# A hybrid encoder layer: FFN2's weights loaded during attention, and w_down's product two chunks behind gate and up

## Chip, cores and metric

The kernel runs on the 8 cores of one Trainium2 chip. The metric is the device time of one execution, in microseconds, of the slowest core; lower is better. The profile is of one execution, read on its slowest core, core 4.

## What is computed

One layer on a token grid of 1024 x 1024 (tokens x width), all in float32:

```python
for l in range(DEPTH):
    x = x + 0.5 * swiglu(rmsnorm(x, norm_ffn1[l]), w1_gate[l], w1_up[l], w1_down[l])
    h = rmsnorm(x, norm_mix[l])
    proj = h @ w_in[l]
    ...
    x = x + jnp.concatenate([y_ml, y_na], axis=-1) @ w_out[l]
    x = x + 0.5 * swiglu(rmsnorm(x, norm_ffn2[l]), w2_gate[l], w2_up[l], w2_down[l])
    x = rmsnorm(x, norm_final[l])

def swiglu(x, w_gate, w_up, w_down):
    return (jax.nn.silu(x @ w_gate) * (x @ w_up)) @ w_down
```

The inner width of the feed-forward networks is 2816. Between them stand an mLSTM (y_ml) and a neighbourhood attention (y_na), whose outputs go through w_out. The change touches the second feed-forward network, FFN2, and the loads ahead of it.

## The kernel before

Each engine gets one hand-written list of instructions per phase; semaphores tie them together. There are four phases: the first feed-forward network, the projection w_in, the mixers (`mix`, line 1528), and `finish` (line 2181), which holds the end of w_out's product, FFN2 and the last norm. In the last two a core works on its own 128 tokens.

FFN2's 2816 inner columns are cut into 11 chunks of 256. A chunk of gate and up is 128 x 8 x 512 numbers (f_raw), a chunk of w_down 128 x 2 x 1024 (f_down). Products are made from split operands: a rounded high half (ScalarE, an activation with Copy) and the rest as low half (a subtraction), and three matmuls for each block: high by high, high by low and low by high (`split_product`, line 91). So every weight passes through three engines:

- gate and up: DMA into one of four slots of f_raw (`load`, line 2145, order of slots in line 2117); ScalarE rounds each of two halves (f_w_hi, line 2172); VectorE subtracts (f_w_lo, line 2178). Two buffers each.
- w_down: DMA into one of three slots of f_down (line 2152); ScalarE rounds the whole chunk (f_d_hi, line 2256); GpSimd subtracts (f_d_lo, line 2244). Two buffers each.
- activations: SiLU of gate on ScalarE (f_silu, line 2286), times up on VectorE (f_act, line 2328), two transposes on TensorE (line 2379), rounding on ScalarE (f_a_hi, line 2294), subtraction on VectorE (f_a_lo, line 2333). Two buffers each.

TensorE's round c: the first half of gate and up of chunk c (12 matmuls), the transposes of chunk c-1, the second half (12), w_down's product of chunk c-1 (12), which waits for f_a_lo and f_d_lo of c-1. Chunk 10's transposes and product follow the loop.

ScalarE's round c: SiLU of c, the two halves of gate and up of c+2, the rounding of the activations of c (which waits for the transposes of c), the rounding of w_down's chunk c+1. VectorE's round: f_act of c, first half of f_w_lo of c+2, f_a_lo of c, second half of f_w_lo of c+2. GpSimd only subtracts for w_down.

SP (SyncE) issues the loads of FFN2 in one list. Chunk 0 of w_down, chunks 0 to 2 of gate and up and w_out are issued by the mixers' phase (lines 1617 to 1640); chunk 3 of gate and up, chunk 1 of w_down and all others by `finish` (lines 2221 to 2234). A load of gate and up waits until the slot's earlier chunk has been subtracted (`load_weights`), one of w_down likewise (`load_down`).

Of the kernel before, what the change touches and what calls it, by code (L numbers as in the profile page):

```python
# [18 lines left out]
F32 = mybir.dt.float32  # L19
F32R = mybir.dt.float32r  # L20
# [1507 lines left out]
def mix(nc, mem, sh, units, rpb_dram, gn_dram, ident, banks, prefetch):  # L1528
# [17 lines left out]
    mask = mem.at("ml_mask", 203.5, [P, DIRS, P])  # L1546
    hs = mem.at("ml_h", 191.5, [P, MLH, MLD])
    h_squares = mem.at("ml_squares", 193.5, [P, MLH, MLD])
    y_ml = mem.at("y_ml", 199.5, [P, MLH, MLD])
    y_ml_t = mem.at("y_mlT", 201.5, [P, MLH, P])  # L1550
    gn = mem.at("ml_gn", 156.75, [P, MLH, MLD])
# [65 lines left out]
    def sync(sp):  # L1617
# [492 lines left out]
class Prefetch:  # L2110
# [5 lines left out]

    SLOT = (0, 1, 2, 0, 3, 1, 2, 0, 3, 1, 2)

    def __init__(self, mem, w_out, w_gate, w_up, w_down, norm_gain):
# [61 lines left out]
def finish(nc, mem, x, mixed_in, weights, final_gain, out_dram, stored, ident, banks):  # L2181
# [6 lines left out]
    junk = mem.at("f_junk", 207, [P, D])  # L2188
    silu, act_tile = mem.at("f_silu", 155.5, [P, 2 * P]), mem.at("f_act", 156.5, [P, 2 * P])
    w_hi, w_lo, w_ready = weights.w_hi, weights.w_lo, weights.w_ready  # L2190
    d_hi = [mem.at(f"f_d_hi{i}", at, [P, 2, D], F32R) for i, at in enumerate((23, 71))]
    d_lo = [mem.at(f"f_d_lo{i}", at + 8, [P, 2, D], F32R) for i, at in enumerate((23, 71))]
    a_hi, a_lo = mem.at("f_a_hi", 151.5, [P, 2, 2, P], F32R), mem.at("f_a_lo", 153.5, [P, 2, 2, P], F32R)
    g_all = mem.at("final_g", 19, [P, D])
# [25 lines left out]

    def sync(sp):
        for name in mixed_in.y_ready:
            sp.wait_ge(*name)
        sp.dma_start(g_all[:], final_gain.rearrange("o d -> (o d)").partition_broadcast(P)).then_inc(final_loaded, 16)
        load_weights(sp, 3)
        sp.wait_ge(mixed, HALVES)
        weights.load_down(sp, 1)
        weights.load(sp, 4)
        weights.load_down(sp, 2)
        for c in range(5, COUNT):  # L2230
            load_weights(sp, c)
            load_down(sp, c - 2)
        load_down(sp, COUNT - 2)
        load_down(sp, COUNT - 1)
        for half in range(HALVES):
            cols = slice(half * BANK, (half + 1) * BANK)
            sp.wait_ge(result_ready, half + 1)
            sp.dma_start(out_dram[:, cols], result[:, cols]).then_inc(stored, 16)
        sp.wait_ge(stored, 16 * HALVES)

    def gpsimd(pool):
        for c in range(COUNT):
            pool.wait_ge(d_high, c + 1)
            pool.tensor_tensor(d_lo[c % 2][:], weights.down[c % RING][:], d_hi[c % 2][:].bitcast(F32), ALU.subtract)\  # L2244
                .then_inc(d_ready, 1)

    def scalar(act):
# [34 lines left out]
        for c in range(COUNT):  # L2282
# [8 lines left out]
            act.wait_ge(act_turned, c + 1)  # L2291
            if c >= 2:
                act.wait_ge(down_done, c - 1)
            act.activation(a_hi[:, c % 2], act_bank(c)[:, 0:2 * P].rearrange("p (f t) -> p f t", t=P), ACT.Copy).then_inc(a_high, 1)
            if c + 1 < COUNT:
                high_down(c + 1)
        statistic(1, junk)

    def vector(dve):
# [24 lines left out]
        for c in range(COUNT):  # L2324
# [24 lines left out]
    def tensor(pe):  # L2349
# [159 lines left out]
```

## Time and profile before

| what | us |
|---|---|
| runs, median of 3 | 1017.42 |
| runs, lowest and highest | 1014.37, 1141.74 |
| the profiled execution | 1009.88 |
| its span, slowest core (core 4) | 1008.1 |
| spans of the eight cores | 1000.8 to 1008.1 |
| TensorE busy in the span | 974.9 (97%) |
| VectorE busy | 704.6 (70%) |
| ScalarE busy | 438.7 (44%) |
| GpSimd busy | 380.4 (38%) |

The span runs from the first to the last instruction of a core; the execution's own time is a little longer. A busy share is a mean over stages that are limited by different things, and TensorE's matmuls overlap in the records (a matmul of 128x512 is shown with 0.39 us, and the next one starts earlier), so the distance between starts tells more than the busy time. PE is TensorE, PEld its loading of weights, DVE VectorE, ACT ScalarE, POOL GpSimd, SP SyncE.

### The profile page before, as it was taken

The page shows a single profiled execution, that of the slowest core. Times are in us where ns is not written, and L with a number is a line of the kernel's source. Part 1 is how long each engine was busy: PE and PEld are TensorE (multiplying, and loading weights), DVE is VectorE, ACT ScalarE, POOL GpSimd, SP SyncE. Part 2 cuts the span into 40 slices and gives each one's busy share as a digit, 9 for nine tenths or more (in the row PEclk, how much of TensorE's full clock was granted, in tenths as well). Part 3 has the DMA queues.
Part 4 walks back from the last instruction along what each step waited for, and adds up shares of the span by engine and source line. Part 5 has one row for each costly group of instructions (what it writes and reads, how often), then busy time and mean ns, then how long its engine had stood idle before and what let it go on. Part 6 is the DMA issues. An engine that isn't in the chain of part 4 may idle for free.

```text
span 1008.1 us, 11987 instructions; the slowest of 8 cores (1000.8 to 1008.1 us)
## 1 busy us (share of the span) xinstructions
PE 974.9 (97%) x4461; PEld 796.3 (79%) x4461; DVE 704.6 (70%) x901; ACT 438.7 (44%) x654; POOL 380.4 (38%) x203
## 2 busy tenths in 40 slices
PE   5999999999999999999999999999999999999986
PEld 5888888888888888887788888888778788767774
DVE  5896876766766766737887657772679666659875
ACT  6752544244244234233343433652344613677663
POOL 0227666736736636404645214300000051016543
PEclk9999999999999999999999999999999999999999
DMA  8203353332332332189973336003322776679980
GB/s 250 85 1 116 103 157 95 115 105 94 115 104 95 115 104 96 73 256 312 305 218 124 95 96 184 12 1 105 87 56 75 152 151 220 198 235 304 295 271 21
DMA packets 99931, 141.03 MB, mean 140 GB/s; under 512 B 20801, under 2 KB 69122, under 8 KB 98466
## 3 DMA queue, kind: packets, MB, share of 16 engines
q1 hardware_dynamic: 90658, 122.80, 40.8%
q10 hardware_dynamic: 9024, 17.30, 5.5%
q8 instruction: 36, 0.59, 0.2%
q14 instruction: 21, 0.17, 0.1%
q0 software_dynamic: 192, 0.16, 0.1%
HBM read 119.44 MB, written 20.81 MB: 139 GB/s over the span
## 4 chain that ended last, share of the span: by engine, by line
PE 77%; DVE 7%; DMA 6%; issue 4%; ACT 4%; POOL 2%; SPq 1%; POOLq 0%; DVEq 0%; ACTq 0%
PE bank L93 23%; PE bank L95 23%; PE bank L94 23%; DMA f_down<-w_down 3%; DMA down<-w_down 2%; DVE conv_sum L1360 1%; PE bank L2025 1%; DVE f_w_lo L2178 1%; POOL f_d_lo L2244 1%; ACT f_w_hi L2172 1%; DMA a_x<-x 1%; DVE w_lo L1084 1%; PE bank L1505 1%; PE bank L594 1%; PE bank L1470 1%
## 5 line engine op out<-in xcount | busy, mean ns | idle before, releaser
L93 PE MATMUL bank<-b_hi,a_w_hi 128*128 128x512 f32 x560 | 217.8, 389 | 0.0
L94 PE MATMUL bank<-b_lo,a_w_hi 128*128 128x512 f32 x560 | 217.8, 389 | 0.0
L95 PE MATMUL bank<-b_hi,a_w_lo 128*128 128x512 f32 x560 | 217.8, 389 | 0.0
L93 PE MATMUL bank<-down_hi,act_hi 128*128 128x512 f32 x308 | 120.2, 390 | 3.1 <-DVE down_lo L828 2.8
L95 PEld LDWEIGHTS bank<-b_hi,a_w_lo 128*128 128x128 f32 x560 | 105.1, 188 | 21.9
L94 PEld LDWEIGHTS bank<-b_lo,a_w_hi 128*128 128x128 f32 x560 | 105.1, 188 | 21.8
L93 PEld LDWEIGHTS bank<-b_hi,a_w_hi 128*128 128x128 f32 x560 | 105.1, 188 | 21.7
L95 PE MATMUL bank<-down_hi,act_lo 128*128 128x512 f32 x308 | 119.9, 389 | 0.0
L94 PE MATMUL bank<-down_lo,act_hi 128*128 128x512 f32 x308 | 119.9, 389 | 0.0
L803 POOL TENSOR_TENSOR down_sum<-down,down 128x1024 f32<-128x1024 f32 (+1 forms) x30 | 74.5, 2485 | 106.6 <-DVE down_lo L828 96.1
L351 POOL TENSOR_TENSOR a_w_sum<-raw_up 128x512 f32<-128x512 f32 x50 | 72.1, 1452 | 110.7 <-PE bank L95 51.0
L351 POOL TENSOR_TENSOR a_w_sum<-raw_gate 128x512 f32<-128x512 f32 x50 | 76.8, 1555 | 85.9 <-DMA raw_gate<-w_gate 60.0
L291 DVE TENSOR_TENSOR a_w_lo<-a_w_sum,a_w_hi 128x512 fp32r<-128x512 f32 x100 | 100.8, 1009 | 2.0 <-ACT a_w_hi L284 2.0
L2244 POOL TENSOR_TENSOR f_d_lo<-f_down,f_d_hi 128x2048 fp32r<-128x2048 f32 x11 | 56.2, 5112 | 107.8 <-ACT f_d_hi L2256 107.8
L2178 DVE TENSOR_TENSOR f_w_lo<-f_raw,f_w_hi 128x2048 fp32r<-128x2048 f32 (+1 forms) x24 | 79.2, 3303 | 10.3 <-ACT f_w_hi L2172 10.2
L538 DVE TENSOR_TENSOR up_acc<-up_acc,bank 128x512 f32<-128x512 f32 x80 | 53.1, 684 | 47.0 <-PE bank L95 26.3
L429 ACT ACTIVATE up_acc<-bank 128x512 f32<-128x512 f32 x40 | 22.9, 598 | 129.8 <-PE bank L95 95.9
L93 PEld LDWEIGHTS bank<-down_hi,act_hi 128*128 128x128 f32 x308 | 57.8, 188 | 17.3 <-issue 4.7
L824 DVE TENSOR_TENSOR act_lo<-raw_act,act_hi 128x1024 fp32r<-128x1024 f32 (+1 forms) x41 | 64.8, 1582 | 9.1 <-ACT act_hi L812 9.1
L538 DVE TENSOR_TENSOR gate_acc<-gate_acc,bank 128x512 f32<-128x512 f32 x80 | 53.0, 683 | 25.9 <-PE bank L95 15.9
L95 PEld LDWEIGHTS bank<-down_hi,act_lo 128*128 128x128 f32 x308 | 57.8, 188 | 12.2
L94 PEld LDWEIGHTS bank<-down_lo,act_hi 128*128 128x128 f32 x308 | 57.8, 188 | 11.6
(293 smaller groups left out, 1848.1 us busy)
## 6 DMA issues: line engine op xcount, KB each, us to landing
raw_act<-act_scratch ACTq DMA_DIRECT2D x30, 512.0 KB, 5.2
act_scratch<-act_sums SPq DMA_DIRECT2D x11, 1280.0 KB, 4.5
proj_raw<-w_in SPq DMA_DIRECT2D x48, 256.0 KB, 6.5
raw_up<-w_up SPq DMA_DIRECT2D x11, 1024.0 KB, 7.6
f_down<-w_down SPq DMA_DIRECT2D x11, 1024.0 KB, 15.0
f_raw<-w_gate SPq DMA_DIRECT2D x11, 1024.0 KB, 13.0
f_raw<-w_up SPq DMA_DIRECT2D x11, 1024.0 KB, 15.4
raw_gate<-w_gate SPq DMA_DIRECT2D x10, 1024.0 KB, 6.2
```

The costliest lines, as they stand in the source:

```text
L93: pe.matmul(out, w_hi, r_hi, start=first, stop=False)
L94: pe.matmul(out, w_hi, r_lo, start=False, stop=False)
L95: return pe.matmul(out, w_lo, r_hi, start=False, stop=last)
L291: dve.tensor_tensor(w_lo[m][:, n], source, w_hi[m][:, n].bitcast(F32), ALU.subtract).then_inc(w_ready[m], 1)
L351: pool.tensor_tensor(w_sum[m][:, n], raw_block(m, left), raw_block(m, right), ALU.add if sign > 0 else ALU.subtract).then_inc(w_summed, 1)
L429: act.activation(acc[m][:, block[0], block[1]], banks[PLACE[s, n] % 8][:], ACT.Copy, scale=float(sign))\
L538: dve.tensor_tensor(part, part, banks[PLACE[s, n] % 8][:], ALU.add if sign > 0 else ALU.subtract)\
L594: return pe.transpose(turn_place(half, kd)[:, j * P:(j + 1) * P], x[:, 4 * half + j, kd * P:(kd + 1) * P], ident[:])
L803: pool.tensor_tensor(self.b_sum[rank % self.RING_SUM][:, 0:width], first, second, ALU.add if sign > 0 else ALU.subtract).then_inc(self.sum ...
L824: dve.tensor_tensor(self.a_lo[i][:, 0:width], source, self.a_hi[i][:, 0:width].bitcast(F32), ALU.subtract).then_inc(self.a_ready, 1)
L2178: dve.tensor_tensor(lo, raw, hi.bitcast(F32), ALU.subtract).then_inc(self.w_ready, 1)
L2244: pool.tensor_tensor(d_lo[c % 2][:], weights.down[c % RING][:], d_hi[c % 2][:].bitcast(F32), ALU.subtract)\
```

## The change

1. Loads. The mixers' phase now also issues chunk 3 of gate and up, once the attention's bias has been prepared, and chunks 1 and 2 of w_down, once the last maximum of the attention loop has been taken. Slots of f_raw go round in order (c % 4). `finish` starts with chunk 4 of gate and up, ahead of its wait for the mixers' outputs, and issues w_down's chunk c-2 ahead of gate and up's chunk c. For this, tiles are moved in memory: two of f_down's slots to where the attention's bias was, the second f_w_hi to a part of w_out's place, four of the mLSTM's tiles away from slot 3.
2. TensorE. A round is now all of gate and up of c, w_down's product of c-2, the transposes of c-1. After the loop follow the transposes of chunk 10 and the products of chunks 9 and 10.
3. ScalarE. The rounding of w_down's chunk c, no longer of c+1, stands behind the rounding of the activations of c; chunk 10 follows chunk 9 directly.
4. Buffers. The activations' high and low halves have three buffers instead of two; w_down's chunk 10 has a third buffer of its own.

```diff
@@ mix: sync
+        sp.wait_ge(bias_ready, PAIRS)
+        prefetch.load(sp, 3)
+        sp.wait_ge(n_max, 2 * STEPS)
+        for c in range(1, 3):
+            prefetch.load_down(sp, c)
@@ Prefetch
-    SLOT = (0, 1, 2, 0, 3, 1, 2, 0, 3, 1, 2)
+    SLOT = tuple(c % 4 for c in range(COUNT))
-        self.down = [mem.at(f"f_down{i}", at, [P, 2, D]) for i, at in enumerate((211, 87, 95))]
-        self.w_hi = [mem.at(f"f_w_hi{i}", at, [P, KD, BANK], F32R) for i, at in enumerate((103, 39))]
+        self.down = [mem.at(f"f_down{i}", at, [P, 2, D]) for i, at in enumerate((211, 39, 47))]
+        self.w_hi = [mem.at(f"f_w_hi{i}", at, [P, KD, BANK], F32R) for i, at in enumerate((103, 87))]
@@ finish: tiles
-    d_hi = [mem.at(f"f_d_hi{i}", at, [P, 2, D], F32R) for i, at in enumerate((23, 71))]
+    d_hi = [mem.at(f"f_d_hi{i}", at, [P, 2, D], F32R) for i, at in enumerate((23, 71, 191))]
+    d_slot = lambda c: 2 if c == COUNT - 1 else c % 2
@@ finish: sync
+        load_weights(sp, 4)
         for name in mixed_in.y_ready:
             sp.wait_ge(*name)
         sp.dma_start(g_all[:], final_gain.rearrange("o d -> (o d)").partition_broadcast(P)).then_inc(final_loaded, 16)
-        load_weights(sp, 3)
-        sp.wait_ge(mixed, HALVES)
-        weights.load_down(sp, 1)
-        weights.load(sp, 4)
-        weights.load_down(sp, 2)
         for c in range(5, COUNT):
+            load_down(sp, c - 2)
             load_weights(sp, c)
-            load_down(sp, c - 2)
@@ finish: scalar, high_down
-            if c >= 2:
+            if 2 <= c < COUNT - 1:
                 act.wait_ge(down_done, c - 1)
-            act.activation(d_hi[c % 2][:], weights.down[c % RING][:], ACT.Copy).then_inc(d_high, 1)
+            act.activation(d_hi[d_slot(c)][:], weights.down[c % RING][:], ACT.Copy).then_inc(d_high, 1)
@@ finish: scalar, round c
             act.wait_ge(act_turned, c + 1)
-            if c >= 2:
-                act.wait_ge(down_done, c - 1)
-            act.activation(a_hi[:, c % 2], act_bank(c)[:, 0:2 * P].rearrange("p (f t) -> p f t", t=P), ACT.Copy).then_inc(a_high, 1)
-            if c + 1 < COUNT:
-                high_down(c + 1)
+            if c >= 3:
+                act.wait_ge(down_done, c - 2)
+            act.activation(a_hi[:, c % 3], act_bank(c)[:, 0:2 * P].rearrange("p (f t) -> p f t", t=P), ACT.Copy).then_inc(a_high, 1)
+            if 0 < c < COUNT - 1:
+                high_down(c)
+            if c == COUNT - 2:
+                high_down(COUNT - 1)
@@ finish: tensor, round c
-            gate_up(c, range(QK))
-            if c:
-                turn(c - 1)
-            gate_up(c, range(QK, KD)).then_inc(done, 1)
-            if c:
-                down(c - 1)
+            gate_up(c, range(KD)).then_inc(done, 1)
+            if c >= 2:
+                down(c - 2)
+            if c:
+                turn(c - 1)
         turn(COUNT - 1)
+        down(COUNT - 2)
         down(COUNT - 1)
```

ScalarE at the start of FFN2, before. The names end in the buffer's number: f_down_197 holds w_down's chunk 1, f_down_198 chunk 2; f_raw_194 chunk 2 of gate and up.

```order
L2286 ACTIVATE f_silu<-bank,f_rstd 128x256
L2172 ACTIVATE f_w_hi_199<-f_raw_194 128x2048 x2
L2294 ACTIVATE f_a_hi<-bank 128x256
L2256 ACTIVATE f_d_hi_243<-f_down_197 128x2048
L2286 ACTIVATE f_silu<-bank,f_rstd 128x256
```

The same place now: chunk 1 of w_down is rounded behind the second f_a_hi instead of the first.

```order
L2288 ACTIVATE f_silu<-bank,f_rstd 128x256
L2177 ACTIVATE f_w_hi_199<-f_raw_194 128x2048 x2
L2296 ACTIVATE f_a_hi<-bank 128x256
L2288 ACTIVATE f_silu<-bank,f_rstd 128x256
L2177 ACTIVATE f_w_hi_200<-f_raw_195 128x2048 x2
L2296 ACTIVATE f_a_hi<-bank 128x256
L2258 ACTIVATE f_d_hi_243<-f_down_197 128x2048
```

TensorE around the transposes of chunk 9, in the last round of the loop, before: they stand between the two halves of gate and up of chunk 10.

```order
L93 MATMUL bank<-f_w_hi_199,f_h_hi 128x512
L94 MATMUL bank<-f_w_lo_201,f_h_hi 128x512
L95 MATMUL bank<-f_w_hi_199,f_h_lo 128x512
L2379 MATMUL bank<-ident,f_act 128x128 x2
L93 MATMUL bank<-f_w_hi_199,f_h_hi 128x512
```

The same transposes now, merged with those of chunk 10 to four: they stand behind the product of chunk 8 (f_d_hi_242) and are followed by that of chunk 9 (f_d_hi_243).

```order
L93 MATMUL bank<-f_d_hi_242,f_a_hi 128x512
L94 MATMUL bank<-f_d_lo_245,f_a_hi 128x512
L95 MATMUL bank<-f_d_hi_242,f_a_lo 128x512
L2383 MATMUL bank<-ident,f_act 128x128 x4
L93 MATMUL bank<-f_d_hi_243,f_a_hi 128x512
```

## Rows read from the trace of the kernel before

**Rows 1.** The page's first line.

```profile
span 1008.1 us, 11987 instructions; the slowest of 8 cores (1000.8 to 1008.1 us)
```

**Rows 2.** Timeline of PE: start, us, engine, line, operation, idle before it.

```profile
895.93 0.50 PE L93 MATMUL bank<-f_w_hi,f_h_hi 128*128 128x512 f32 x1 [0.82 <-DVE f_h_lo L2318]
896.27 0.39 PE L94 MATMUL bank<-f_w_lo,f_h_hi 128*128 128x512 f32 x1
...
904.00 0.39 PE L95 MATMUL bank<-f_w_hi,f_h_lo 128*128 128x512 f32 x1
...
913.55 0.38 PE L2379 MATMUL bank<-ident,f_act 128*128 128x128 f32 x2
...
991.37 0.44 PE L2379 MATMUL bank<-ident,f_act 128*128 128x128 f32 x2 [0.94 <-DVE f_act L2328]
...
997.12 0.38 PE L2379 MATMUL bank<-ident,f_act 128*128 128x128 f32 x2
998.83 0.47 PE L93 MATMUL bank<-f_d_hi,f_a_hi 128*128 128x512 f32 x1 [1.33 <-POOL f_d_lo L2244]
```

**Rows 3.** Windows: us, busy of PE, PEld, DVE, ACT, POOL, clock, DMA share, GB/s.

```profile
933.00:943.00 10.00, 9.93 (x45) 7.84 (x44) 10.00 (x5) 6.48 (x6) 6.74 (x1) 1.00 0.99 283
...
963.00:973.00 10.00, 8.71 (x38) 6.85 (x38) 6.84 (x4) 6.15 (x5) 4.63 (x1) 1.00 1.00 300
973.00:983.00 10.00, 8.80 (x32) 7.04 (x33) 7.17 (x5) 7.07 (x6) 4.63 (x1) 0.83 0.59 209
```

**Rows 4.** Transfers from 903 to 973 us, all queues.

```profile
DMA packets 15669, 21.25 MB, mean 304 GB/s; under 512 B 325, under 2 KB 13874, under 8 KB 15667
```

**Rows 5.** Waits from 800 us on: total us, times, longest.

```profile
ACT f_d_hi L2256 <- DMA f_down<-w_down: 14.8, 5, 4.5
...
PE bank L93 <- DVE f_a_lo L2333: 4.7, 7, 2.1
...
PE bank L93 <- POOL f_d_lo L2244: 1.3, 1, 1.3
```

**Rows 6.** Timeline of DVE.

```profile
905.25 2.29 DVE L2178 TENSOR_TENSOR f_w_lo<-f_raw,f_w_hi 128x2048 fp32r<-128x2048 f32 x1 [0.89 <-ACT f_w_hi L2172]
...
926.21 2.28 DVE L2178 TENSOR_TENSOR f_w_lo<-f_raw,f_w_hi 128x2048 fp32r<-128x2048 f32 x1
...
949.14 4.66 DVE L2178 TENSOR_TENSOR f_w_lo<-f_raw,f_w_hi 128x2048 fp32r<-128x2048 f32 x1 [1.32 <-ACT f_w_hi L2172]
...
997.96 0.42 DVE L2333 TENSOR_TENSOR f_a_lo<-bank,f_a_hi 128x256 fp32r<-128x256 f32 x1 [2.36 <-ACT f_a_hi L2294]
```

**Rows 7.** Timeline of POOL.

```profile
926.55 6.41 POOL L2244 TENSOR_TENSOR f_d_lo<-f_down,f_d_hi 128x2048 fp32r<-128x2048 f32 x1 [5.34 <-ACT f_d_hi L2256]
...
947.02 4.63 POOL L2244 TENSOR_TENSOR f_d_lo<-f_down,f_d_hi 128x2048 fp32r<-128x2048 f32 x1 [4.88 <-ACT f_d_hi L2256]
...
994.11 4.58 POOL L2244 TENSOR_TENSOR f_d_lo<-f_down,f_d_hi 128x2048 fp32r<-128x2048 f32 x1 [5.34 <-ACT f_d_hi L2256]
```

**Rows 8.** Timeline of ACT.

```profile
906.92 0.37 ACT L2294 ACTIVATE f_a_hi<-bank 128x256 fp32r<-128x256 f32 x1
907.18 1.91 ACT L2256 ACTIVATE f_d_hi<-f_down 128x2048 fp32r<-128x2048 f32 x1
...
909.34 3.72 ACT L2172 ACTIVATE f_w_hi<-f_raw 128x2048 fp32r<-128x2048 f32 x2
...
997.54 0.38 ACT L2294 ACTIVATE f_a_hi<-bank 128x256 fp32r<-128x256 f32 x1 [0.95 <-PE bank L2379]
```

**Rows 9.** Timeline of PE around its longest wait in FFN2.

```profile
974.20 0.50 PE L93 MATMUL bank<-f_d_hi,f_a_hi 128*128 128x512 f32 x1 [2.12 <-DVE f_a_lo L2333]
...
975.44 0.63 PE L94 MATMUL bank<-f_d_lo,f_a_hi 128*128 128x512 f32 x1
```

**Rows 10.** Timeline of PE on core 3.

```profile
984.37 0.50 PE L93 MATMUL bank<-f_d_hi,f_a_hi 128*128 128x512 f32 x1 [1.77 <-DVE f_a_lo L2333]
```

**Rows 11.** The window of core 3 that holds this wait.

```profile
983.00:993.00 10.00, 7.70 (x34) 6.09 (x35) 8.40 (x5) 2.02 (x4) 5.19 (x1) 1.00 0.01 2
```

More of the change, by code:

```diff
@@ L1546, in mix @@
     mask = mem.at("ml_mask", 203.5, [P, DIRS, P])
[L1547 to L1550, printed above, removed]
+    hs = mem.at("ml_h", 207, [P, MLH, MLD])
+    h_squares = mem.at("ml_squares", 209, [P, MLH, MLD])
+    y_ml = mem.at("y_ml", 23, [P, MLH, MLD])
+    y_ml_t = mem.at("y_mlT", 209, [P, MLH, P])
     gn = mem.at("ml_gn", 156.75, [P, MLH, MLD])
@@ L2188, in finish @@
     junk = mem.at("f_junk", 207, [P, D])
-    silu, act_tile = mem.at("f_silu", 155.5, [P, 2 * P]), mem.at("f_act", 156.5, [P, 2 * P])
+    silu, act_tile = mem.at("f_silu", 207, [P, 2 * P]), mem.at("f_act", 208, [P, 2 * P])
     w_hi, w_lo, w_ready = weights.w_hi, weights.w_lo, weights.w_ready
-    d_hi = [mem.at(f"f_d_hi{i}", at, [P, 2, D], F32R) for i, at in enumerate((23, 71))]
-    d_lo = [mem.at(f"f_d_lo{i}", at + 8, [P, 2, D], F32R) for i, at in enumerate((23, 71))]
-    a_hi, a_lo = mem.at("f_a_hi", 151.5, [P, 2, 2, P], F32R), mem.at("f_a_lo", 153.5, [P, 2, 2, P], F32R)
+    d_hi = [mem.at(f"f_d_hi{i}", at, [P, 2, D], F32R) for i, at in enumerate((23, 71, 191))]
+    d_lo = [mem.at(f"f_d_lo{i}", at + 8, [P, 2, D], F32R) for i, at in enumerate((23, 71, 191))]
+    d_slot = lambda c: 2 if c == COUNT - 1 else c % 2
+    a_hi, a_lo = mem.at("f_a_hi", 151.5, [P, 3, 2, P], F32R), mem.at("f_a_lo", 154.5, [P, 3, 2, P], F32R)
     g_all = mem.at("final_g", 19, [P, D])
@@ L2243, in gpsimd @@
             pool.wait_ge(d_high, c + 1)
-            pool.tensor_tensor(d_lo[c % 2][:], weights.down[c % RING][:], d_hi[c % 2][:].bitcast(F32), ALU.subtract)\
+            pool.tensor_tensor(d_lo[d_slot(c)][:], weights.down[c % RING][:], d_hi[d_slot(c)][:].bitcast(F32), ALU.subtract)\
                 .then_inc(d_ready, 1)
@@ L2332, in vector @@
             dve.wait_ge(a_high, c + 1)
-            dve.tensor_tensor(a_lo[:, c % 2], act_bank(c)[:, 0:2 * P].rearrange("p (f t) -> p f t", t=P),
-                              a_hi[:, c % 2].bitcast(F32), ALU.subtract).then_inc(a_ready, 1)
+            dve.tensor_tensor(a_lo[:, c % 3], act_bank(c)[:, 0:2 * P].rearrange("p (f t) -> p f t", t=P),
+                              a_hi[:, c % 3].bitcast(F32), ALU.subtract).then_inc(a_ready, 1)
             if c + 2 < COUNT:
@@ L2387, in down @@
                 for f in range(2):
-                    last = split_product(pe, y_bank(half)[:], a_hi[:, c % 2, f], a_lo[:, c % 2, f], d_hi[c % 2][:, f, cols],
-                                         d_lo[c % 2][:, f, cols], c == 0 and f == 0, c == COUNT - 1 and f == 1)
+                    last = split_product(pe, y_bank(half)[:], a_hi[:, c % 3, f], a_lo[:, c % 3, f], d_hi[d_slot(c)][:, f, cols],
+                                         d_lo[d_slot(c)][:, f, cols], c == 0 and f == 0, c == COUNT - 1 and f == 1)
                 if half == HALVES - 1 or c == COUNT - 1:
```

## Prediction

> **What bounds the kernel now.** I read the span line first, then TensorE's timeline in the last phase, the second feed-forward network (FFN2), then its windows, its transfers, its waits, and the other engines' timelines. FFN2's first product starts at 895.93 us and the span ends at 1008.1 [rows 1, 2]; all that the change reorders lies in these 112 us, apart from three loads.
>
> Three things are nearly full there. TensorE runs a matmul each 0.227 us (34 steps from 896.27 to 904.00), so a chunk's 36 take 8.2 us and its two transposes 0.44: 8.6 us [rows 2]. The transposes of chunk 1 (913.55) and of chunk 9 (991.37) are 77.8 us apart, 9.73 for each of eight chunks [rows 2]: some 1.1 us of each is lost. The DMA engines are 0.99 and 1.00 busy in two of the 10-us windows, and move 304 GB/s from 903 to 973 us; a chunk needs three transfers of 1024 KB, 3.15 MB, so 10.3 us [rows 3, 4]. The reader sees it in the waits: ScalarE stood 14.8 us for w_down's loads; TensorE itself 4.7 us for the low half of the activations and 1.3 for that of w_down [rows 5].
>
> The third is a pair of engines. VectorE's subtraction for half a chunk of gate and up takes 2.28 us alone, but 4.66 at 949.14, where GpSimd's subtraction for w_down runs from 947.02 for 4.63: it ends 2.15 us after GpSimd. The other way round, GpSimd's lasts 6.41 when it asks at 926.55 while VectorE's runs until 928.49: it ends 4.47 us after that [rows 6, 7]. They run one after the other.
>
> **The loads that move.** Chunk 3 of gate and up (2.1 MB) and chunks 1 and 2 of w_down (2.1 MB) go ahead of FFN2, and chunk 4 waits only for chunk 0's split. At 304 GB/s that takes 14 us from the full stretch. On SP they stand behind chunks 1 and 2, with nothing behind them that the attention loop needs; the final gain, now behind chunk 4, is read at the very end. I put their cost at nothing. What they buy is ScalarE's wait, worth what becomes late next allows. The tiles' new places add no instruction; I count them as nothing too.
>
> **TensorE's new order.** A round is now gate and up of k+2 (24 matmuls), w_down of k (12), then the transposes of k+1. The wait for the low activations goes: they have a round of time. But the other producer of w_down's product has moved too. ScalarE rounded w_down's next chunk behind each activation rounding; now it rounds the same chunk k (line 2256), behind an activation rounding that waits for chunk k's transposes, at the end of the round before. So w_down's split has one gate and up as cover. From the start T of chunk k's transposes:
>
> - activations rounded on ScalarE from T+0.42 (997.12 to 997.54), subtracted on VectorE from T+0.84 for 0.42 [rows 2, 6, 8];
> - VectorE's second half of gate and up k+2 is next in its queue: T+1.2 to T+3.5, at 2.28 [rows 6];
> - ScalarE rounds w_down k from T+0.7 for 1.91 (906.92 to 907.18), so GpSimd asks at T+2.7 [rows 8];
> - GpSimd's work lies behind VectorE's: 3.5 + 4.47 = T+7.95 [rows 6, 7];
> - TensorE starts w_down k 0.14 later, T+8.1 (994.11 + 4.58 to 998.83 is this step) [rows 2, 7].
>
> TensorE meanwhile does gate and up k+2: the first half from T+0.14, the second from T+3.55, as its subtraction ends; the last matmul starts at T+6.2. It then stands some 1.7 us. Twelve matmuls, the first step 0.34 (895.93 to 896.27), take 2.8, and the next transposes start at T+10.9 [rows 2]. **A round of 10.9 against 9.73.** ScalarE goes on with SiLU and two halves of gate and up in 3.72 (from 909.34), to T+6.7; VectorE subtracts the first of them when GpSimd is done, to T+10.2, still before T+10.9 [rows 6, 8]. Behind the waiting matmuls on TensorE stand the very transposes that start the next chain, so the wait comes back each round and no lead builds up.
>
> Are the loads fast enough? Chunk c-2 of w_down is issued when the subtraction of chunk c-5 ends, T+8 by that chunk, with gate and up of c right behind; 3.15 MB land by T+18.3 [rows 4]. ScalarE wants the latter at the SiLU of chunk c-2, two rounds and 3 us on, T+24.8. Hidden by 6 us.
>
> **The clock.** After a wait of 2.12 us TensorE fell to half its 2.4 GHz: matmuls last 0.63 us instead of 0.39 and the window's granted clock is 0.83 [rows 2, 3, 9]. Core 3 waited 1.77 us and stayed at 1.00 [rows 10, 11]. My pause is 1.7, so I keep the full clock. The Trainium skill ("TensorE: Matmul & The Clock Gate", section "A second HAM failure mode: psum-queue depth-cycling") says that frequent short pauses between groups of matmuls can make the clock swing though no single one is long. By that rule every round would pay. The trace so far speaks against it: seven such waits, in most rounds, and a clock of 1.00 in both full windows [rows 3, 5]. What it would do here is the first rival.
>
> **Start and tail.** Before chunk 1's transposes stand 84 matmuls and one pair of transposes: 895.93 + 0.11 + 84 x 0.227 + 0.44 = 915.55, and 0.4 for waiting on a subtraction that ends at 907.54 [rows 2, 6]: 916.0, against 913.55. Eight rounds of 10.9 bring chunk 9's transposes to 1003.2, against 991.37. Then ScalarE rounds the last two chunks of w_down in a row, ending at T+2.6 and T+4.5; VectorE has nothing left in GpSimd's way, which needs 2 x 4.63 from T+2.7: T+12.0. The last product starts at T+12.1, 1015.3; SiLU, transposes and product before it fit beside that even at half clock. From the last product's start to the end it was 1008.1 - 998.83 = 9.3 us, the same code [rows 1, 2]: span 1024.6.
>
> **Sum.** 2.5 us before chunk 1's transposes, 9.4 in eight rounds, 4.6 in the tail: 16.5 on 1008.1. The profiled execution took 1009.9, 1.8 more than its span; it becomes 1026.4. The two shorter of the runs shown, 1014.4 and the median 1017.4, lie 4.5 and 7.5 above the profiled one. I take the 4.5: 1031, which is 1.3% over the median. About 2% is what a measurement of this kernel can tell from no change.
>
> Unknown costs. GpSimd's subtraction next to VectorE's: if it could start at once, T+2.7 + 4.63, a round is 0.6 shorter, 5 us in all (1026). Were it to start before VectorE's, gate and up would wait for both, 4 us a round; VectorE asks 1.5 us earlier, so this gets no weight. I take the 4.47 of the nearest row. The moved loads: between nothing and the 14 us that they take; they start after what FFN2 wants first, so nothing.
>
> **Rivals.**
>
> 1. *The clock falls in the new pauses.* Place: TensorE's wait for w_down's low half. Price 1.7 us each: a clock of 0.83 over 10 us is 3.4 us at half speed [rows 3]. In all eight rounds 13.6, so 1044.6; in half of them 1038. For it: 1.7 in every round is close to 2.12. Against: core 3's 1.77. Chance 0.12.
>
> 2. *TensorE never waits, and the kernel is not slower.* It decides at the end of gate and up, T+5.8: if w_down's low half is there, 2.3 us sooner than my T+8.1, a round is TensorE's own 8.6. Chunk 9's transposes are then at 916.0 + 8 x 8.6 = 984.8, the span ends at 1006.2, and runs take 1012.5. For it: ScalarE's 14.8 us for the loads are gone [rows 5]. Against: GpSimd's 4.63 alone, from T+2.7, ends at T+7.3 [rows 7]. Chance 0.08.
>
> 3. *The loads are late again.* Each gate and up load stands on SP behind a w_down load that waits for GpSimd. It decides when 3.15 MB take over 16.8 us, under 187 GB/s; at 171 a round is 11.7 and the time 1037. Against: the poorest full window moved 283 [rows 3]. Chance 0.05.
>
> **How the numbers follow.** My case holds 0.75, with an own range of 1025 to 1037: the shorter subtraction below, the 7.5 us instead of 4.5 and 0.3 a round above. 1020 to 1041 takes in half of rival 1 and all of rival 3 and leaves out rival 2. Slower by over 2% begins at 1037.8: most of rival 1, a part of 3 and a tenth of my own case, 0.22. Faster by over 2% means 997, under even rival 2: 0.02. Within 2%: 0.76.
>
> **What would show it.** In the changed kernel: transposes 10.9 us apart from chunk 1 to 9; TensorE's longest wait by sum on GpSimd's f_d_lo, 1.5 to 2 us in each round; no wait of ScalarE on f_down; holes in the DMA share; the last product 12 us after chunk 9's transposes. Transposes 8.6 to 9.7 apart would refute the chain; matmuls that last 0.63 us in the rounds would show rival 1; ScalarE's waits on f_raw or f_down rival 3.

## The result and the profile after

| what | before | after |
|---|---|---|
| median of 4 runs, us | 1015.89 | 1028.13 |
| lowest to highest | 1014.01 to 1141.74 | 1026.71 to 1029.96 |
| the profiled execution | 1009.88 | 1029.96 |
| its span, slowest core | 1008.1 (core 4) | 1028.2 (core 5) |

The changed kernel takes 1.0125 of the time before, 95% interval [1.0105, 1.0145]: slower by 1.25%, which is clear of the interval but under 2%. In some executions two or more cores have a lower granted clock than the others and the time is longer; the ratios leave out those where it is clearly longer, the medians and highest times don't.

The page's first line, against [rows 1]:

```profile
span 1028.2 us, 11985 instructions; the slowest of 8 cores (1020.3 to 1028.2 us)
```

TensorE's timeline (start, us, engine, line, operation, idle before it), against [rows 2]:

```profile
899.08 0.50 PE L93 MATMUL bank<-f_w_hi,f_h_hi 128*128 128x512 f32 x1 [0.82 <-DVE f_h_lo L2322]
...
919.20 0.38 PE L2383 MATMUL bank<-ident,f_act 128*128 128x128 f32 x2
...
922.71 0.50 PE L93 MATMUL bank<-f_w_hi,f_h_hi 128*128 128x512 f32 x1 [0.36 <-DVE f_w_lo L2183]
...
927.25 0.47 PE L93 MATMUL bank<-f_d_hi,f_a_hi 128*128 128x512 f32 x1 [1.49 <-POOL f_d_lo L2246]
...
930.06 0.38 PE L2383 MATMUL bank<-ident,f_act 128*128 128x128 f32 x2
...
1006.33 0.38 PE L2383 MATMUL bank<-ident,f_act 128*128 128x128 f32 x2
...
1011.66 0.69 PE L2383 MATMUL bank<-ident,f_act 128*128 128x128 f32 x2 [4.95 <-DVE f_act L2332]
1013.66 0.76 PE L93 MATMUL bank<-f_d_hi,f_a_hi 128*128 128x512 f32 x1 [1.31 <-POOL f_d_lo L2246]
...
1018.91 0.44 PE L93 MATMUL bank<-f_d_hi,f_a_hi 128*128 128x512 f32 x1
```

The reader sees one round between 919.20 and 930.06, and the eight rounds from 919.20 to 1006.33: 87.13 us, 10.89 each, where [rows 2] have 77.8 and 9.73. FFN2 lasts from 899.08 to 1028.2, 129.1 us against 112.2. The 16.9 more come from three places: chunk 1's transposes stand 20.12 us behind the first product instead of 17.62 (2.5), the eight rounds give 9.3, and from chunk 9's transposes to the last product it is 12.58 us instead of 7.46 (5.1). From there to the end it is 9.3 us in both. The other 3.1 us of the span's 20.1 lie ahead of FFN2, which starts at 899.08 instead of 895.93.

The waits of FFN2 (in all, times, longest), against [rows 5]:

```profile
PE bank L93 <- POOL f_d_lo L2246: 13.5, 9, 1.5
...
PE bank L2383 <- DVE f_act L2332: 5.0, 1, 5.0
...
PE bank L93 <- DVE f_w_lo L2183: 3.4, 9, 0.4
```

ScalarE's 14.8 us for w_down's loads are gone, and no wait for a transfer is left. In their place TensorE itself stands 1.5 us in each of nine rounds, for GpSimd.

The chain that makes it wait, in one round: the transposes at 919.20, then ScalarE's timeline,

```profile
919.61 0.38 ACT L2296 ACTIVATE f_a_hi<-bank 128x256 fp32r<-128x256 f32 x1 [4.73 <-PE bank L2383]
919.89 1.91 ACT L2258 ACTIVATE f_d_hi<-f_down 128x2048 fp32r<-128x2048 f32 x1
...
1007.02 3.70 ACT L2258 ACTIVATE f_d_hi<-f_down 128x2048 fp32r<-128x2048 f32 x2
```

VectorE's,

```profile
920.03 0.43 DVE L2337 TENSOR_TENSOR f_a_lo<-bank,f_a_hi 128x256 fp32r<-128x256 f32 x1 [3.86 <-ACT f_a_hi L2296]
920.37 2.28 DVE L2183 TENSOR_TENSOR f_w_lo<-f_raw,f_w_hi 128x2048 fp32r<-128x2048 f32 x1
...
924.00 5.25 DVE L2183 TENSOR_TENSOR f_w_lo<-f_raw,f_w_hi 128x2048 fp32r<-128x2048 f32 x1 [0.95 <-ACT f_w_hi L2177]
```

and GpSimd's:

```profile
921.88 5.22 POOL L2246 TENSOR_TENSOR f_d_lo<-f_down,f_d_hi 128x2048 fp32r<-128x2048 f32 x1 [27.16 <-ACT f_d_hi L2258]
...
1009.00 9.01 POOL L2246 TENSOR_TENSOR f_d_lo<-f_down,f_d_hi 128x2048 fp32r<-128x2048 f32 x2 [5.67 <-ACT f_d_hi L2258]
```

ScalarE starts w_down's rounding 0.69 behind the transposes and GpSimd asks at 2.68. VectorE is busy until 922.65; GpSimd ends at 927.10, 4.45 after that, and TensorE goes on at 927.25, 8.05 behind the transposes. VectorE's next subtraction, asked for at 924.00, ends at 929.25, 2.15 after GpSimd.

The windows (us; busy of PE, PEld, DVE, ACT, POOL; clock; DMA share; GB/s), against [rows 3]:

```profile
923.00:933.00 10.00, 8.51 (x38) 6.49 (x37) 7.40 (x4) 5.29 (x6) 4.35 (x2) 1.00 0.33 97
...
953.00:963.00 10.00, 8.10 (x36) 6.05 (x35) 7.96 (x4) 5.43 (x4) 5.21 (x1) 1.00 0.99 291
...
1003.00:1013.00 10.00, 3.92 (x16) 2.74 (x16) 1.00 (x3) 6.10 (x7) 4.33 (x2) 0.79 0.00 0
1013.00:1028.00 15.00, 8.24 (x24) 6.24 (x24) 3.61 (x8) 1.65 (x5) 5.01 (x2) 0.73 0.10 36
```

The clock is 1.00 in the rounds and falls only in the tail.

### The profile page after: what moved, and what is told of

Its sections match the earlier page's. It is cut to its first block, busy times and chain, and to the rows that moved or that the text cites. A ratio compares the mean times of both kernels' runs of the same rounds, so it can differ in the third digit from the quotient of the medians.

```text
span 1028.2 us, 11985 instructions; the slowest of 8 cores (1020.3 to 1028.2 us)
## 1 busy us (share of the span) xinstructions
PE 978.5 (95%) x4461; PEld 795.8 (77%) x4461; DVE 699.6 (68%) x901; ACT 437.2 (43%) x654; POOL 379.6 (37%) x203
## 4 chain that ended last, share of the span: by engine, by line
PE 78%; DVE 6%; POOL 5%; DMA 4%; ACT 4%; issue 3%; SPq 1%; DVEq 0%; ACTq 0%; POOLq 0%
PE bank L93 24%; PE bank L95 24%; PE bank L94 24%; POOL f_d_lo L2246 5%; DMA down<-w_down 2%; ACT f_d_hi L2258 2%; DVE conv_sum L1360 1%; PE bank L2030 1%; DMA raw_gate<-w_gate 1%; DVE w_lo L1084 1%; PE bank L1505 1%; DMA proj_raw<-w_in 1%; PE bank L1470 1%; PE bank L1930 1%; PE bank L1945 1%
## 5 line engine op out<-in xcount | busy, mean ns | idle before, releaser
L291 DVE TENSOR_TENSOR a_w_lo<-a_w_sum,a_w_hi 128x512 fp32r<-128x512 f32 x100 | 97.4, 975 | 0.0
L2183 DVE TENSOR_TENSOR f_w_lo<-f_raw,f_w_hi 128x2048 fp32r<-128x2048 f32 (+1 forms) x24 | 71.3, 2974 | 10.6 <-ACT f_w_hi L2177 10.4
L824 DVE TENSOR_TENSOR act_lo<-raw_act,act_hi 128x1024 fp32r<-128x1024 f32 (+1 forms) x41 | 63.1, 1540 | 12.6 <-ACT act_hi L812 12.6
L828 DVE TENSOR_TENSOR down_lo<-down_sum,down_hi 128x1024 fp32r<-128x1024 f32 (+1 forms) x30 | 43.0, 1433 | 35.0 <-ACT down_hi L817 34.9
```

Of the source, the lines that this page charges most:

```text
L291: dve.tensor_tensor(w_lo[m][:, n], source, w_hi[m][:, n].bitcast(F32), ALU.subtract).then_inc(w_ready[m], 1)
L824: dve.tensor_tensor(self.a_lo[i][:, 0:width], source, self.a_hi[i][:, 0:width].bitcast(F32), ALU.subtract).then_inc(self.a_ready, 1)
L828: dve.tensor_tensor(self.b_lo[j][:, 0:width], source, self.b_hi[j][:, 0:width].bitcast(F32), ALU.subtract)\
L2183: dve.tensor_tensor(lo, raw, hi.bitcast(F32), ALU.subtract).then_inc(self.w_ready, 1)
```

## The experiments

My theory was the prediction's chain: w_down's split now starts at the end of the round before its product, through ScalarE and then through two engines that take turns. Its rivals were that the loads, the moved tiles and the third buffers cost the time, and that TensorE's order itself does. Each kernel was compared with the kernel before on the same chip; the latter's medians lay at 1011 to 1012 us there. Diffs are against the changed kernel unless said otherwise; "..." in a diff stands for lines left out.

**1. The split a chunk earlier (early_split).** ScalarE rounds w_down's chunk c+1 behind the activations of c again, as before; TensorE's order and the loads stay as changed. The own buffer of chunk 10 is no longer needed.

```diff
-            if 0 < c < COUNT - 1:
-                high_down(c)
-            if c == COUNT - 2:
-                high_down(COUNT - 1)
+            if c + 1 < COUNT:
+                high_down(c + 1)
```

> The changed kernel with one thing put back: ScalarE rounds w_down's chunk c+1 (not c) behind the activations of chunk c, so the split has a round more. Theory (the loss is the split of w_down, which starts at the transposes and ends 8.1 us later, after gate and up): TensorE's wait for GpSimd's f_d_lo goes; what binds next is VectorE and GpSimd taking turns, 2 x 2.28 + 4.47 plus small steps, so transposes come 9.3 to 9.6 us apart instead of 10.90; the last product starts about 7.5 us after chunk 9's transposes instead of 12; FFN2 takes about 112 us and the time about 1013 to 1018, no slower than before. Rival 1 (it is TensorE's new order itself, or the tiles' new places): rounds stay at 10.9 and the time at 1028. Rival 2 (the loads bind once the round is shorter): ScalarE waits for f_raw or f_down, rounds of 10.3.

1010.12 us, ratio 0.9993 [0.9982, 1.0004]: the whole loss is gone. The waits and TensorE's timeline:

```profile
PE bank L93 <- DVE f_w_lo L2183: 5.3, 9, 0.8
```

```profile
916.60 0.38 PE L2381 MATMUL bank<-ident,f_act 128*128 128x128 f32 x2
...
944.49 0.38 PE L2381 MATMUL bank<-ident,f_act 128*128 128x128 f32 x2
...
954.74 0.47 PE L93 MATMUL bank<-f_w_hi,f_h_hi 128*128 128x512 f32 x1 [0.65 <-DVE f_w_lo L2183]
...
990.74 0.38 PE L2381 MATMUL bank<-ident,f_act 128*128 128x128 f32 x2
...
998.29 0.63 PE L95 MATMUL bank<-f_d_hi,f_a_lo 128*128 128x512 f32 x1
```

No wait on f_d_lo is left; eight rounds take 74.14 us, 9.27 each (forecast: 9.3 to 9.6, and 1013 to 1018 us in all). Where w_down is rounded is the cause. What TensorE waits for now is the low half of gate and up, 5.3 us in nine waits. The row at 998.29 is the last matmul of chunk 9's product; chunk 10's starts 0.43 us later, 8.0 us after chunk 9's transposes instead of 12.6.

**2. The other parts alone (loads_only, order_only, before_again).** loads_only keeps the new loads, the tiles' new places and the activations' third buffer, with ScalarE as in early_split and TensorE's order as before, so that against early_split it differs in TensorE's order alone; order_only keeps the new orders of both engines and issues the loads as before; before_again is the kernel before, unchanged. loads_only:

```diff
-            gate_up(c, range(KD)).then_inc(done, 1)
-            if c >= 2:
-                down(c - 2)
+            gate_up(c, range(QK))
             if c:
                 turn(c - 1)
+            gate_up(c, range(QK, KD)).then_inc(done, 1)
+            if c:
+                down(c - 1)
         turn(COUNT - 1)
-        down(COUNT - 2)
```

order_only:

```diff
-        sp.wait_ge(bias_ready, PAIRS)
-        prefetch.load(sp, 3)
-        sp.wait_ge(n_max, 2 * STEPS)
-        for c in range(1, 3):
-            prefetch.load_down(sp, c)
...
-        load_weights(sp, 4)
...
+        weights.load(sp, 3)
+        sp.wait_ge(mixed, HALVES)
+        weights.load_down(sp, 1)
+        load_weights(sp, 4)
+        weights.load_down(sp, 2)
         for c in range(5, COUNT):
+            load_weights(sp, c)
             load_down(sp, c - 2)
-            load_weights(sp, c)
```

> Only the loads, the tiles and the third buffer of the activations of the change; TensorE, ScalarE, VectorE and GpSimd in the order of the kernel before. Theory (VectorE and GpSimd taking turns lie just under the loads): ScalarE's 14.8 us of waits for f_down vanish, but a round falls only from 9.73 to 9.3 to 9.6, so the time is 1 to 5 us under the kernel before, 1011 to 1015. Rival (the loads were the bound of the kernel before): rounds of 8.6 to 9.0, 1004 to 1009.

> The change without its loads: they are issued where the kernel before issues them, in the same order. Theory: the round is set by the split's chain, 10.9 us, and the loads fit beside it (3.15 MB in 10.3 us), so 1027 to 1030 as with the loads. Rival (the loads ahead of FFN2 bring a gain that the new order hides): ScalarE waits for f_raw or f_down by 2 us or more in the first rounds, and the time is 1032 to 1042.

> The kernel before, unchanged, profiled once more: how far do profiled executions and FFN2's length differ from one to the next? I expect FFN2 (from the first matmul of gate and up to the end) at 112 to 116 us on the slowest core, against 112.2 in the first profile: its loads are the one part that depends on what the other cores do. If it is 116, the difference between the 16.9 us that FFN2 lost between the two profiles and the 12.7 us between the medians is explained. If it is 112 again, the difference lies ahead of FFN2.

loads_only took 1006.83 us, ratio 0.9958 [0.9943, 0.9972]; order_only 1030.35, 1.0168 [1.0137, 1.0199] (its two runs with all cores at 0.99 took 1025.86 and 1026.54, 1.5% over the kernel before); before_again 1010.93, 1.0002 [0.9992, 1.0012]. The changed kernel itself, run once more with the next group, took 1027.53, 1.0161 [1.0143, 1.0178].

> The changed kernel once more, beside the others on one chip, to compare with order_only at 1.0168 of the kernel before. Theory (the early loads are worth nothing under the new order): the same ratio within 0.003, that is 1.013 to 1.020. Rival (they are worth something): 1.010 or less.

order_only's waits and timeline:

```profile
PE bank L93 <- POOL f_d_lo L2245: 13.5, 9, 1.5
```

```profile
915.50 0.38 PE L2382 MATMUL bank<-ident,f_act 128*128 128x128 f32 x2
...
1002.67 0.38 PE L2382 MATMUL bank<-ident,f_act 128*128 128x128 f32 x2
```

It has the whole loss without the loads: 87.17 us in eight rounds, 10.90 each, and the same 13.5 us of waiting as the changed kernel. So under the new order the early loads are worth nothing either way. Under the old order they are worth 0.4%, taken together with the places and the third buffer; loads_only's timeline:

```profile
913.10 0.38 PE L2381 MATMUL bank<-ident,f_act 128*128 128x128 f32 x2
...
987.03 0.38 PE L2381 MATMUL bank<-ident,f_act 128*128 128x128 f32 x2
```

It makes 9.24 of the 9.73 of [rows 2], with no wait for a transfer.

Set beside early_split it shows a second, smaller cost that the whole-kernel ratio of early_split hides. Both have rounds of 9.2 to 9.3, but TensorE's new order takes 3.3 us more (1010.12 against 1006.83; the two intervals don't overlap). In the profiles 2.5 us of it lie before chunk 1's transposes (20.14 us behind the first product instead of 17.59) and 0.8 behind chunk 9's. So of the 20.7 us between loads_only and the changed kernel (1027.53), 17.4 come from where w_down is rounded and 3.3 from TensorE's order.

ScalarE's waits in before_again show what the loads take away, and that [rows 5] had rather little of it:

```profile
ACT f_d_hi L2256 <- DMA f_down<-w_down: 20.6, 6, 6.3
```

FFN2 lasts 115.2 us on this core, the slowest (from 895.05 to 1010.3), 3 more than in the first profile; on the other seven it lasts 109.9 to 112.2.

**3. A shorter last step of the chain (vector_low).** GpSimd's subtraction goes to VectorE, behind the second half of gate and up (chunk 0's ahead of everything), everything else as changed. If the chain holds the round, 2.28 us in place of GpSimd's 5.22 must shorten it.

```diff
     def gpsimd(pool):
-        for c in range(COUNT):
-            pool.wait_ge(d_high, c + 1)
-            pool.tensor_tensor(d_lo[d_slot(c)][:], weights.down[c % RING][:], d_hi[d_slot(c)][:].bitcast(F32), ALU.subtract)\
-                .then_inc(d_ready, 1)
+        pass
@@ vector
+        def low_down(c):
+            dve.wait_ge(d_high, c + 1)
+            dve.tensor_tensor(d_lo[d_slot(c)][:], weights.down[c % RING][:], d_hi[d_slot(c)][:].bitcast(F32), ALU.subtract)\
+               .then_inc(d_ready, 1)
...
+            if 0 < c < COUNT - 1:
+                low_down(c)
+            if c == COUNT - 2:
+                low_down(COUNT - 1)
```

> The changed kernel with w_down's low half made by VectorE (behind its second half of gate and up) instead of GpSimd; ScalarE's and TensorE's order are those of the change. Theory (the chain from the transposes is what costs, and GpSimd's 4.47 us behind VectorE's is its longest step): the low half is ready at T+3.5+2.3 = T+5.8, before gate and up end at T+6.4; the wait on it goes and rounds fall from 10.90 to 9.2 to 9.3, which is what the remaining pause for the second half of gate and up leaves; time 13 to 16 us under the changed kernel. Rival (early_split won by freeing TensorE or ScalarE some other way, not by this step's length): rounds stay over 10.

1016.45 us, ratio 1.0046 [1.0029, 1.0063], 11.1 us under the changed kernel beside it. TensorE's timeline:

```profile
915.69 0.38 PE L2390 MATMUL bank<-ident,f_act 128*128 128x128 f32 x2
...
979.32 0.38 PE L2390 MATMUL bank<-ident,f_act 128*128 128x128 f32 x2
...
993.07 0.38 PE L2390 MATMUL bank<-ident,f_act 128*128 128x128 f32 x2
```

Seven rounds take 63.6 us, 9.09 each: the chain held them. The eighth takes 13.75, and that I had not expected. The waits and SP's timeline tell why:

```profile
ACT f_w_hi L2177 <- DMA f_raw<-w_up: 9.0, 3, 5.6
```

```profile
904.05 0.58 SPq L2153 DMA_DIRECT2D f_raw<-w_up  x1
...
921.37 0.37 SPq L2157 DMA_DIRECT2D f_down<-w_down  x1
```

SP issues nothing for 17 us. The next load in its list, chunk 4 of w_down, waits until chunk 1 has been subtracted, at 921.35; chunk 6 of gate and up stands behind it, though its slot is free from 910.07 on, when VectorE has done chunk 2. A round's 3.15 MB in 9.09 us would be 346 GB/s, more than the 304 of [rows 4]: such rounds live on the lead of the early loads, and the hole throws some 11 us of it away. It is the prediction's rival 3, in a kernel with a shorter round. It also took back a part of what I had expected of the edit, 13 to 16 us.

**4. The same with SP's list turned round (vector_queue).** The diff is against vector_low.

```diff
         for c in range(5, COUNT):
-            load_down(sp, c - 2)
             load_weights(sp, c)
+            load_down(sp, c - 2)
```

> vector_low with one change on SP: gate and up of chunk c is issued ahead of w_down's chunk c-2, as in the kernel before, and so isn't held until the subtraction of w_down's chunk c-5. In vector_low SP stood still from 904.6 to 921.4 us and the loads of chunks 9 and 10 came up to 5.6 us late. Theory (the order on SP cost the lead, and the lead is what a round of 9.1 us lacks): the gate and up load of chunk 6 is issued 8 to 10 us sooner, at about 912, chunk 9's transposes come 73 us after chunk 1's (rounds of 9.1 to the end) instead of 77.4, and the time is 3 to 5 us under vector_low, 1011 to 1013. Rival (3.15 MB a chunk at 300 GB/s is too slow for such rounds whatever the order): ScalarE still waits 5 us or more for f_raw or f_down and less than 2 us are won.

Its seven runs took 1011.64 to 1057.68 us. The ratio, 1.0053 [1.0017, 1.0089], takes in three of 1019 to 1021 in which two cores had a granted clock of 0.97, so I don't go by it. The three runs in which no core's clock fell like this took 1011.64, 1011.87 and 1013.63, 3 to 5 us under vector_low, on another chip, where the kernel before is 1 us faster. SP's and TensorE's timelines, read on core 1 (clock 0.992 over the span):

```profile
912.95 0.37 SPq L2153 DMA_DIRECT2D f_raw<-w_gate  x1
```

```profile
918.55 0.38 PE L2390 MATMUL bank<-ident,f_act 128*128 128x128 f32 x2
...
991.26 0.38 PE L2390 MATMUL bank<-ident,f_act 128*128 128x128 f32 x2
```

The load that vector_low issues at 921.78 stands at 912.95 here. No wait for a transfer is left, and all eight rounds take 9.09 (72.7). The order of the list was the cause of the late loads.

**5. The next holder of the round (early_lock).** In early_split VectorE's first half of f_w_lo is drawn out by GpSimd, and the second stands behind f_a_lo, which waits for the transposes:

```profile
949.29 5.30 DVE L2183 TENSOR_TENSOR f_w_lo<-f_raw,f_w_hi 128x2048 fp32r<-128x2048 f32 x1 [0.95 <-ACT f_w_hi L2177]
```

It ends at 954.59, and TensorE's wait at 954.74 is for this first half. early_lock is early_split, against which its diff is, with both halves ahead of f_a_lo.

```diff
-                weights.low(dve, c + 2, [0])
+                weights.low(dve, c + 2)
...
-            if c + 2 < COUNT:
-                weights.low(dve, c + 2, [1])
```

> early_split with VectorE's two halves of gate and up subtracted one after the other, ahead of the low half of the activations. What held early_split's round at 9.26 us? Theory A (a loop: transposes, low activations, second half of gate and up at T+3.5, then 24 matmuls): its pauses of about 1 us at T go, and the next bound, GpSimd and VectorE taking turns, gives 9.0 to 9.1 a round; 1 to 3 us under early_split. Theory B (the turns of GpSimd and VectorE were the bound already): rounds stay at 9.2 to 9.3.

1007.48 us, ratio 0.9961 [0.9946, 0.9975]. Timelines of TensorE, VectorE and GpSimd:

```profile
916.17 0.38 PE L2379 MATMUL bank<-ident,f_act 128*128 128x128 f32 x2
...
960.84 0.38 PE L2379 MATMUL bank<-ident,f_act 128*128 128x128 f32 x2
...
970.46 0.47 PE L93 MATMUL bank<-f_w_hi,f_h_hi 128*128 128x512 f32 x1 [0.22 <-DVE f_w_lo L2183]
...
987.76 0.38 PE L2379 MATMUL bank<-ident,f_act 128*128 128x128 f32 x2
```

```profile
956.75 6.88 DVE L2183 TENSOR_TENSOR f_w_lo<-f_raw,f_w_hi 128x2048 fp32r<-128x2048 f32 x2 [1.32 <-ACT f_w_hi L2177]
```

```profile
954.63 4.65 POOL L2246 TENSOR_TENSOR f_d_lo<-f_down,f_d_hi 128x2048 fp32r<-128x2048 f32 x1 [4.37 <-ACT f_d_hi L2258]
...
963.53 4.63 POOL L2246 TENSOR_TENSOR f_d_lo<-f_down,f_d_hi 128x2048 fp32r<-128x2048 f32 x1 [4.26 <-ACT f_d_hi L2258]
```

Rounds of 8.95 (71.59 in eight). GpSimd runs from 954.63 to 959.28, and VectorE's two halves end at 963.63, 4.35 after that, about what the two take alone.

Neither theory quite names what holds the round. Both engines still idle in it, GpSimd 4.3 us and VectorE 1.3. The rows fit a loop that begins at the transposes (960.84) and spans two rounds: ScalarE rounds w_down behind them, GpSimd asks at 963.53 and ends at 968.16, VectorE's first half would end 2.2 us after that, at 970.4 (an estimate from the 4.35 for two), and TensorE's next gate and up begins at 970.46. Its transposes come 8.28 us later, so the loop takes 9.62 + 8.28 = 17.9 us, twice 8.95. In early_split it is the same loop, with VectorE's second half ahead of GpSimd: from 944.49 to 954.74 are 10.25 us, and with 8.26 for the rest 18.5, two of its rounds. The turns of GpSimd and VectorE are links of it; that taking GpSimd out ends it is what the next run shows.

**6. All of it, and GpSimd left out (early_full).** early_lock with w_down's subtraction on VectorE, for chunk c+1 behind f_a_lo of c; the last chunk is ordered so that its SiLU comes ahead of its rounding. The diff is against early_lock.

```diff
             if c == COUNT - 1:
+                high_down(c)
...
-            if c + 1 < COUNT:
-                high_down(c + 1)
+            if c + 2 < COUNT:
+                high_down(c + 1)
@@ vector
+            if c == COUNT - 1:
+                low_down(c)
...
+                low_down(c + 1)
```

> early_lock with w_down's low half on VectorE as well, and in the last round the SiLU ahead of w_down's rounding. Nothing of the split is shared with GpSimd any more; VectorE has 3 x 2.28 + 0.9 = 7.7 us a round. Theory: TensorE's own 8.65 us a round from chunk 1 to 9, the last product 5.5 us after chunk 9's transposes, FFN2 in 104 to 106 us, 1001 to 1006 by the clock of the kernel before at 1011. Rival (loads: 3.15 MB in 8.65 us is 364 GB/s, more than the 304 measured): the last rounds stretch to 10 us with waits of ScalarE on f_raw or f_down, and the time is 1006 to 1010.

999.9 us, ratio 0.9892 [0.9872, 0.9913]: it beats both kernels. Its timeline, window and wait:

```profile
915.62 0.38 PE L2387 MATMUL bank<-ident,f_act 128*128 128x128 f32 x2
...
982.93 0.38 PE L2387 MATMUL bank<-ident,f_act 128*128 128x128 f32 x2
```

```profile
943.00:953.00 10.00, 10.00 (x47) 8.25 (x46) 8.51 (x6) 7.75 (x8) 0.00 (x0) 1.00 0.99 321
```

```profile
ACT f_w_hi L2177 <- DMA f_raw<-w_up: 0.9, 1, 0.9
```

Rounds of 8.41 (67.31 in eight), and TensorE busy 10.00 of 10.00: this is its own pace. Of the 7.6 us that it gains on early_lock 4.3 lie in these rounds and 3.4 behind them, where the last chunk is also ordered otherwise. The transfers give 321 GB/s here and are only just fast enough; a round's 3.15 MB in 8.41 us would be 374, so the lead of the early loads is being used up.

**7. Is it VectorE alone? (before_vector).** The kernel before, with nothing but w_down's subtraction moved from GpSimd to VectorE. The edit to `gpsimd` and the new `low_down` are those of vector_low; VectorE's round, against before:

```diff
             if c + 2 < COUNT:
                 weights.low(dve, c + 2, [1])
+            if c + 1 < COUNT:
+                low_down(c + 1)
```

> The kernel before with w_down's low half on VectorE instead of GpSimd, nothing else. What did the turns of GpSimd and VectorE cost there, where the loads were late? Theory (the loads bound the second half of the loop: ScalarE's waits for f_down of 15 to 21 us): the first rounds get shorter, the loads come later by as much, rounds stay at 9.5 to 9.9 on the mean; 0 to 4 us faster than the kernel before. Rival (the turns were its bound): 6 to 10 us faster.

1011.0 us, ratio 0.9995 [0.9983, 1.0007]: nothing, by the slowest core. But in five of the seven runs behind this ratio the slowest core was one with a granted clock of 0.98. In the seven, the cores at 0.99 or more took 1002.8 us on the mean, against 1005.3 in the kernel before: 2.5 us less, within the 0 to 4 of the theory. Waits, read on core 0 (clock 0.998):

```profile
ACT f_d_hi L2253 <- DMA f_down<-w_down: 20.6, 6, 5.2
...
PE bank L2384 <- DVE f_act L2331: 7.0, 4, 2.7
```

Two rounds of 8.4 at the start, then up to 11.35: without the early loads the transfers hold the rest, and the faster rounds reach them sooner. The eight rounds take 77.1 us here and 73.0 to 74.7 on cores 1 to 3. The loads with their places and buffer are worth 0.4%, the subtraction alone nothing on the slowest core and 0.25% on cores with a full clock, and all of it together with the new order and the earlier split 1.1%.

That TensorE's new order has a part in this gain is not shown. With the old order the first rounds reach 8.4 us as well, and loads_only beside early_split has the old one 3.3 us ahead. No run has the loads and VectorE's subtraction under the old order; it might be faster than early_full.

## Why the prediction was right, and where it was off

- *The chain.* Forecast: GpSimd asks at T+2.7, w_down's product at T+8.1, a round of 10.9. Measured: 2.68, 8.05, 10.89. early_split gives the chain a round more and the loss of the rounds goes with it; vector_low shortens its last step and the rounds fall to 9.09. The cause is shown from both ends.
- *The loads.* Forecast: nothing, either way. order_only has the full loss without them. But the reading "what they buy is worth what becomes late next allows" left unsaid that in the kernel before they would have been worth 0.4% (loads_only, with the new places and the third buffer).
- *The clock.* Forecast: full in pauses of 1.7 us, on core 3's 1.77 [rows 10, 11]. Measured: nine pauses of 1.5 and a clock of 1.00 in every window of the rounds. Rival 1 did not happen. The rule of the Trainium skill ("TensorE: Matmul & The Clock Gate", section "A second HAM failure mode: psum-queue depth-cycling"), by which frequent short pauses make the clock swing, is not what this trace shows for one pause in each 10.9 us.
- *The start.* 2.5 us forecast, 2.5 measured. Twelve matmuls more now stand ahead of these transposes; early_split beside loads_only shows the same 2.5 without the chain.
- *The tail.* Forecast 4.6, measured 5.1. The step that failed is "SiLU, transposes and product before it fit beside that even at half clock". TensorE stood 4.95 us for f_act and then 1.31 for GpSimd's first subtraction, and the twelve matmuls of chunk 9's product started 0.44 apart (5.25 us from 1013.66 to 1018.91) instead of 0.23. The prediction's own rows say so: chunk 9's low half at T+2.7+4.63, then twelve matmuls at half clock, some 5.4 us, are T+12.8, later than its T+12.1. GpSimd was done at 1018.01; the product of chunk 9, not GpSimd, came last, by 0.9 us.
- *The sum.* 16.5 forecast for FFN2, 16.9 measured on the slowest cores. The changed kernel lies 16.3 us above before at a ratio of 1.0161 (0.0161 x 1012), while the first comparison gives 12.2, with before at 1015.9 instead of 1012.
- *From the profiled execution to plain runs.* The step that failed is "I take the 4.5". The changed kernel's profiled execution (1029.96) is not shorter than its plain runs (1028.13), so nothing was to be added for it. The forecast of 1031 is 2.9 us over the median. That it did not miss by the whole 4.5 is luck: the part ahead of FFN2, which the sum leaves as it was, took 3.1 us more in this profile than in [rows 2]. FFN2's start on the slowest core lay between 894.5 and 899.1 in the profiles of kernels whose code ahead of it differs in three loads at most, in no order that goes with these loads; what moves it stays open. So does why before took 1015.9 in the first comparison and 1011 to 1012 in the others. before_again's 3 us more of FFN2, with longer waits for transfers, would fit a kernel that is bound by them, but they stand on one core of eight, and that is argued, not shown.
- *Rival 2.* "A round is TensorE's own 8.6" was mis-sized: early_full measures 8.41. The two transposes cost 0.23 us between matmuls, not the 0.44 that I read from their records' length. With it the rival's time would have been some 2 us lower. The rival's rounds are within reach (early_full, with the split a chunk earlier); with the split where the change has it, no run came under 9.09 (vector_low, vector_queue).
- *Rival 3.* It did not happen in the changed kernel, at rounds of 10.9. The prediction tested its condition against rounds of 10.9 alone, which the transfers can follow; at 9.1 they can't, and vector_low shows that the lead, and so the hole of 17 us in SP's list, then decides.

## What to carry to other kernels

When a consumer is moved back by a round, its producers gain nothing unless they keep their old place: write down, for each operand of the moved product, from which event its chain starts and which event ends it, and count the rounds between. If an engine waits in every round, look at whose output releases the next chain; if that stands behind the wait, no buffer and no earlier load shortens the round. And take two changes apart before judging either: here the loads were worth 0.4% and were hidden behind the new orders, which cost 1.7% by themselves. A ratio of 1.00 can hide two effects as well: in early_split the gain of the loads and the cost of TensorE's order cancel.

## What the runs showed of the hardware that I had not expected

- GpSimd's and VectorE's subtractions of two operands in SBUF ran one after the other every time that they met: 5.22 and 5.25 us in a round for 4.6 and 2.3 alone, and 6.88 for two halves that need 4.5. The Trainium skill ("SBUF — State Buffer", section "SBUF: two separate sides") describes a pair of ports that, when a VectorE operation with two inputs in SBUF meets a GpSimd operation that reads SBUF, whichever starts first holds for the whole instruction; the trace agrees, as each of them ended its own full time after the other (4.45, 2.15, 4.35 us). The price of a second engine for such work is thus what it takes from the first: GpSimd needs twice VectorE's time for the same tile (4.6 against 2.3 us), and with GpSimd left idle a round goes from 8.95 (early_lock) to 8.41 us (early_full).
- A pause of 1.5 us in each of nine rounds left TensorE at 1.00. In the one of 4.95 the granted clock was at 0.50, 1.2 GHz, from 1009 us on, while TensorE still stood, and it stayed there for the next twelve matmuls (0.44 us apart). In early_split's pause of 3.16 us it stayed at 1.00; behind it the matmuls still started 0.23 to 0.32 apart five times, and then 0.43 apart seven times. The length of the pause alone doesn't tell when the clock falls.
